# Block 1 of a two-block network with its residual kept features-on-partitions, norms applied late, and the mixers' steps in another order

## The chip, the cores and the metric

The kernel runs on one core of a Trainium2 chip. The metric is the device time of one execution in microseconds. Before the change it is 2187.68 us, the median of three runs (2178.97 to 2189.85).

## What is computed

One sequence of 256 tokens of 1024 features passes two blocks, all in float32. The change touches the first only (condensed here):

```python
def first_block(x, norm_mix, w_in, ...):
    for l in range(DEPTH):          # 2 layers
        h = rms_norm(x, norm_mix[l])
        x = x + hybrid_mixer(h, w_in[l], ...)
        h2 = rms_norm(x, norm_mlp[l])
        x = x + jnp.square(jax.nn.relu(h2 @ w_up[l])) @ w_down[l]
    return x

def hybrid_mixer(h, w_in_l, qn, kn, lb, onorm, w_sb_l, w_dsa_l, w_hg_l, w_out_l):
    (sq, sk, sv, dq, dk, dv, iq, ik, iw, hq, hf, hi, hg,
     g_sb, g_dsa, g_hg) = split(h @ w_in_l)
    y_sb = stick_breaking_attention(sq, sk, sv) @ w_sb_l
    y_dsa = dsa_attention(rope(rms_norm(dq, qn)), rope(rms_norm(dk, kn)), dv, rope(iq), rope(ik), iw) @ w_dsa_l
    o = hgrn2(hq, hf, hi, lb)
    y_hg = (rms_norm(o, onorm) * silu(hg)) @ w_hg_l
    return (sigmoid(g_sb) * y_sb + sigmoid(g_dsa) * y_dsa + sigmoid(g_hg) * y_hg) @ w_out_l
```

`rms_norm(x, g)` is x times the reciprocal root of the mean of its squares over the features (one number for each token), times a gain for each feature. The second block (a hyena layer, a grouped attention layer, and 16 experts behind each) is as before.

## The kernel before

Each engine has a program of its own, written out by hand, and waits on semaphores. Block 1 runs two layers; each has these stages on TensorE.

**Split products.** Every product of block 1 with a weight is made of three passes (`pe_passes`, L475 to L477): ScalarE rounds a weight piece to its high part w_hi (`act_hi`, L1359), GpSimd (in the MLP mostly VectorE) subtracts to get the low part w_lo (`lo_piece`, L1869), and the activations are split likewise into xT_hi and xT_lo. A piece is 1024 elements on 128 partitions. There are PIECES = 3 buffers for w_hi and for w_lo. SyncE fills a ring of 4 slots with 1.5 MB of weights each, three pieces (`Ring.load`, L140). PSUM is four pairs of banks (`Banks`).

**Norm.** x lies with tokens on partitions. ScalarE takes the squares (L1314), VectorE and ScalarE make rs (L1824, L1317, L1826), both scale x into xn (L1829, L1321), TensorE transposes (L461), both evict with the gain (L1839, L1331), then xT_hi (L1339) and xT_lo (L1849). This happens at the start of a layer and again ahead of w_up. All engines meet ahead of each layer.

**Mixers.** `pe_mixers` lists the order by hand: panels of w_in, either with features on partitions (`pe_split_T`: sq, sk, hq0 to hq2, gates g0 to g8; each piece 24 passes of 256 columns) or with tokens on partitions (`pe_split_rows`: sv, d0, d1 of 384 columns, d2 of 328, hi and hs of 256). Between them stand the steps of the three mixers: stick-breaking scores, weights and values of three groups of heads (`sb`), the dsa rows, their turn, index scores, logits and values, and the hgrn levels 128 to 1 (`pe_hg_big`, `pe_hg_small`), whose decays go VectorE (L2090, L2091), ScalarE (exponential), VectorE (L2093, L2094), TensorE, one level at a time. `act_mixers`, `dve_mixers` and `pool_mixers` list the same steps for their engines; each engine takes its list strictly in order.

**w_out and w_down** (`pe_sum_parts`, L816): tokens stationary, weights moving in 512 columns, 96 and 384 passes. `dve_added` (L2203) adds the sum into x. **w_up** (`pe_mlp`, L838): 768 passes of 256 columns, whose evictions make the squared relu in two halves, hid_hi and hid_lo.

```python
def pe_passes(pe, o, w, x, start, stop):
    pe.matmul(o, w[0], x[0], start=start, stop=False)
    pe.matmul(o, w[0], x[1], start=False, stop=False)
    return pe.matmul(o, w[1], x[0], start=False, stop=stop)
```

Of the kernel before, what the change touches and what calls it, by code (L numbers as in the profile page):

```python
# [194 lines left out]
class K:  # L195


    def __init__(self, nc, known, seen, ins, consts, out):
# [2690 lines left out]
```

## Time and profile before

| | |
|---|---|
| median of 3 runs | 2187.68 us |
| profiled execution: time, span | 2181.26 us, 2180.0 us |
| mean granted TensorE clock | 0.904 |
| busy: TensorE, VectorE, ScalarE, GpSimd | 78%, 35%, 30%, 15% |
| first pass of layer 1's mixers to first pass of w_out | 23.19 to 294.13 us |
| w_out, norm, first pass of w_up | 294.13 to 330.06 us |
| w_up, w_down | 330.06 to 423.66, to 513.42 us |
| the same for layer 2 | 526.17, 797.81, 833.11, to 1017.40 us |
| block 2 | from 1018.73 us |

Times are microseconds from the start of the span unless marked ns. The first block is a little under half of the time; the rest doesn't change. A row of a timeline gives start, duration, engine, line, operation, tiles (written <- read), and in brackets how long the engine was idle before it and who released it.

### The profile page before, as it was taken

What the parts mean: (1) busy time and instruction counts of PE and PEld (TensorE: products, weight loads), DVE (VectorE), ACT (ScalarE), POOL (GpSimd) and SP (SyncE); (2) the same over time, 40 slices, a digit from 0 to 9 for tenths busy, and PEclk for the clock granted to TensorE, in tenths of its full rate; (3) what the DMA queues carried; (4) which work ended last, traced back from release to release, by engine and by line L of the source; (5) the groups of instructions that cost most, each with busy time, mean ns of one, the idle gap of its engine ahead of it and who ended that gap; (6) DMA issues with size and microseconds to landing.
All of it is one profiled execution on the core that took longest, in us unless ns stands there. A gap on an engine that the chain in (4) does not pass through costs nothing.

```text
span 2180.0 us, 28493 instructions
## 1 busy us (share of the span) xinstructions
PE 1704.4 (78%) x12290; PEld 1285.9 (59%) x12290; DVE 769.8 (35%) x1165; ACT 647.6 (30%) x942; POOL 331.8 (15%) x201
## 2 busy tenths in 40 slices
PE   6878989998977998997999877647556877656464
PEld 6877869987876878985667544314223645323131
DVE  1474555643275555643533531101001542101011
ACT  4645535534644624533121211000001231000001
POOL 6654420003654620000000100000000000000000
PEclk9998999998998998998899988979787998889796
DMA  6323444544322434554413059999999138999996
GB/s 207 131 87 109 153 135 146 179 179 147 131 97 97 148 118 145 182 189 124 153 58 125 1 220 404 403 405 401 406 402 372 69 113 313 404 404 402 406 401 252
DMA packets 192389, 480.64 MB, mean 220 GB/s; under 512 B 6017, under 2 KB 86216, under 8 KB 192201
## 3 DMA queue, kind: packets, MB, share of 16 engines
q1 hardware_dynamic: 191049, 476.27, 59.0%
q0 software_dynamic: 800, 1.44, 0.3%
q8 instruction: 97, 1.59, 0.3%
q10 hardware_dynamic: 416, 1.11, 0.2%
q14 instruction: 27, 0.22, 0.0%
HBM read 477.76 MB, written 1.05 MB: 220 GB/s over the span
## 4 chain that ended last, share of the span: by engine, by line
PE 60%; DMA 19%; DVE 8%; ACT 6%; issue 3%; SPq 2%; POOL 1%; DVEq 0%; ACTq 0%; POOLq 0%
PE psum L475 10%; PE psum L476 10%; PE psum L477 10%; DMA more_ring<-in_exp_w_up 8%; DMA more_ring<-in_exp_w_down 8%; PE psum L1233 5%; PE psum L885 4%; PE psum L1254 3%; PE psum L1052 3%; DMA ring<-in_exp_w_up 3%; PE psum L568 2%; PE psum L900 2%; SPq L140 2%; PE psum L1216 1%; PE psum L1276 1%
## 5 line engine op out<-in xcount | busy, mean ns | idle before, releaser
L1359 ACT ACTIVATE w_hi<-ring 128x1024 fp32r<-128x1024 f32 (+3 forms) x268 | 264.8, 1002 | 348.4 <-PE psum L477 348.0
L475 PE MATMUL psum<-xT_hi,w_hi 128*128 128x256 f32 x1120 | 329.3, 294 | 46.3 <-issue 30.3
L476 PE MATMUL psum<-xT_lo,w_hi 128*128 128x256 f32 x1120 | 325.3, 290 | 0.0
L477 PE MATMUL psum<-xT_hi,w_lo 128*128 128x256 f32 x1120 | 324.7, 290 | 0.0
L1869 POOL TENSOR_TENSOR w_lo<-ring,w_hi 128x1024 fp32r<-128x1024 f32 (+3 forms) x130 | 287.8, 2232 | 155.5 <-ACT w_hi L1359 149.9
L475 PEld LDWEIGHTS psum<-xT_hi,w_hi 128*128 128x128 f32 x1120 | 223.8, 200 | 51.6 <-issue 48.0
L1869 DVE TENSOR_TENSOR w_lo<-ring,w_hi 128x1024 fp32r<-128x1024 f32 x138 | 169.1, 1226 | 189.5 <-ACT w_hi L1359 189.5
L476 PEld LDWEIGHTS psum<-xT_lo,w_hi 128*128 128x128 f32 x1120 | 224.2, 200 | 0.0
L477 PEld LDWEIGHTS psum<-xT_hi,w_lo 128*128 128x128 f32 x1120 | 223.6, 200 | 0.0
L1254 PE MATMUL psum<-more_ring,low 128*32 128x512 f32 x576 | 121.2, 796 | 119.7 <-DMA more_ring<-in_exp_w_down 78.4
L1233 PE MATMUL psum<-more_ring,xT 128*32 128x256 f32 x1920 | 161.0, 404 | 68.3 <-DMA more_ring<-in_exp_w_up 39.9
L1233 PEld LDWEIGHTS psum<-more_ring,xT 128*32 128x32 f32 x1920 | 85.4, 115 | 136.9 <-DMA more_ring<-in_exp_w_up 53.0
L1624 ACT ACTIVATE low<-psum 128x192 f32<-128x192 f32 (+1 forms) x40 | 15.3, 384 | 430.9 <-PE psum L1254 270.4
L1254 PEld LDWEIGHTS psum<-more_ring,low 128*32 128x32 f32 x576 | 29.3, 141 | 180.6 <-issue 180.6
L1233 PE MATMUL psum<-ring,xT 128*32 128x256 f32 x1152 | 91.8, 390 | 34.0 <-DMA ring<-in_exp_w_up 17.0
L475 PE MATMUL psum<-w_hi,xT_hi 128*128 128x384 f32 (+3 forms) x256 | 90.7, 354 | 28.0 <-POOL w_lo L1869 19.0
L2251 DVE COPY low<-psum 128x512 f32<-128x512 f32 (+1 forms) x10 | 6.4, 636 | 278.3 <-PE psum L1254 276.9
L475 PE MATMUL psum<-w_hi,hid_hi 128*128 128x512 f32 x256 | 101.3, 396 | 0.0
L476 PE MATMUL psum<-w_lo,hid_hi 128*128 128x512 f32 x256 | 101.2, 395 | 0.0
L477 PE MATMUL psum<-w_hi,hid_lo 128*128 128x512 f32 x256 | 101.2, 395 | 0.0
L885 PE MATMUL psum<-xT,ring 128*128 128x256 f32 x416 | 93.1, 386 | 0.3 <-DVE xT L1839 0.3
L1233 PEld LDWEIGHTS psum<-ring,xT 128*32 128x32 f32 x1152 | 51.9, 112 | 69.5 <-DMA ring<-in_exp_w_up 22.2
(356 smaller groups left out, 2531.3 us busy)
## 6 DMA issues: line engine op xcount, KB each, us to landing
more_ring<-in_exp_w_down SPq DMA_DIRECT2D x48, 1536.0 KB, 21.2
more_ring<-in_exp_w_gate SPq DMA_DIRECT2D x40, 1536.0 KB, 19.0
more_ring<-in_exp_w_up SPq DMA_DIRECT2D x40, 1536.0 KB, 19.1
ring<-in_w_in SPq DMA_DIRECT2D x26, 1536.0 KB, 6.5
ring<-in_exp_w_gate SPq DMA_DIRECT2D x24, 1536.0 KB, 19.5
ring<-in_exp_w_up SPq DMA_DIRECT2D x24, 1536.0 KB, 19.3
ring<-in_w_up SPq DMA_DIRECT2D x20, 1536.0 KB, 7.1
ring<-in_w_down SPq DMA_DIRECT2D x20, 1536.0 KB, 6.3
```

The costliest lines, as they stand in the source:

```text
L140: sp.dma_start(self.view(key), src.rearrange("(c p) n -> p c n", p=P)).then_inc(*self.landed[s].up(key, by=16))
L475: pe.matmul(o, w[0], x[0], start=start, stop=False)
L476: pe.matmul(o, w[0], x[1], start=False, stop=False)
L477: return pe.matmul(o, w[1], x[0], start=False, stop=stop)
L568: last = pe.matmul(o[:, q // 2, (q % 2) * T:(q % 2) * T + T], u[:, r, f * P:(f + 1) * P], oT[:, r, :], start=r == 0, stop=r == nrow - 1)
L885: last = pe.matmul(o[:, c // 2, (c % 2) * T:(c % 2) * T + T], u[:, d, c * P:(c + 1) * P], k.xT[:, d, :], start=d == 0, stop=d == ND - 1)
L900: last = pe.matmul(o[:, tt, 0:cols], k.xT[:, d, tt * P:(tt + 1) * P], u[:, d, :], start=d == 0, stop=d == ND - 1)
L1052: last = pe.matmul(pair[tt][:, h, :], k.mainT[:, at + r, tt * P:(tt + 1) * P], u[:, r, h * 512:(h + 1) * 512], start=n == 0 and r == 0, st ...
L1233: last = pe.matmul(o[32 * j:32 * j + 32, b, 0:256], k.xgT[:, r0 + r, 32 * e:32 * e + 32], u[:, r, j * 256:(j + 1) * 256], start=r0 + r == ...
L1254: last = pe.matmul(y[32 * e:32 * e + 32, b, :], k.ehidT[:, e, c, 32 * j:32 * j + 32], k.ring.view(("dn2", i, g, e, r0))[:, r, b * 512:(b + ...
L1359: a.activation(hi, u[:, r, c], ACT.Copy).then_inc(*k.whi.up(n))
L1869: eng.tensor_tensor(lo, u[:, r, c], hi.bitcast(F32), ALU.subtract).then_inc(*k.wlo(n).up(n))
```

## The change

- **Residual.** x is kept as xT, features on partitions; TensorE transposes it once at the start and once back (`pe_rows`) ahead of block 2. The old tile x holds mixT and scratch. The meetings between layers are gone.
- **Late norms.** Panels sv, d0, d1, d2 come first, from x times the gain without the norm (x2_hi by ScalarE L1420, x2_lo by VectorE L1980), and are scaled by rs when evicted (L1476). ScalarE squares x and TensorE sums the squares by a product with a constant (`pe_squares`, 8 passes); the root goes to rb (L1988, L1428, L2000). The other panels use xT_hi, xT_lo of the normed x (L2004, L1431, L2008). For the MLP the norm is applied to the result of w_down (x rb, L2455) before it is added (L2461).
- **w_out and w_down** are weights-stationary: 192 and 768 passes of 256 columns in a layer, weights loaded in slices of columns (rows of 1536 and 1024 bytes), and x is updated group by group of its 8 chunks (GROUPS: 3, 3, 1, 1).
- **Split buffers.** w_lo is written in place over the ring slot; w_hi has PIECES = 5 buffers.
- **Order.** The mixers' steps stand in another order on every engine; the hgrn arguments (`dve_hg_args`, L2272, L2273) are made up to two levels ahead of their use (`dve_hg_level`, L2281, L2282) in two buffers; branch 0 comes ahead of g6; branch 2 is evicted in quarters; the third stick-breaking values are evicted by ScalarE.

```diff
-PIECES = 3
+PIECES = 5
...
+        self.ring_lo = Room(nc, r.at).take("ring_lo", [P, SLOTS, SLOT], F32R)
...
+        self.mixT = self.x[:, :, :].rearrange("p a (b t) -> p (a b) t", t=T)
...
-        self.mixT = self.xT
...
+        self.w_hi = r.take("w_hi", [P, PIECES, D], F32R)
...
+        return hi, self.ring.view(unit, self.ring_lo)[:, a, b], self.ring.view(unit)[:, a, b]
...
+def pe_squares(k, stage, l):
+
+    pe, ps = k.nc.tensor, k.ps
+    o = ps.take(pe, "ss", stage, l)
+    for g, (c0, n) in enumerate(GROUPS):
+        pe.wait_ge(*k.x_squared.at(stage, l, g))
+        for j in range(n):
+            last = pe.matmul(o[:, 0, 0:T], k.negone[:, :], k.sqr[g][:, j, :], start=c0 + j == 0, stop=c0 + j == ND - 1)
+    last.then_inc(*ps.full("ss", stage, l).up("ss", stage, l))
+    if stage == "mlp":
+        ps.give("ss", stage, l)
+
+
...
-    pe_turned(k, ("mix", l))
-    T_("sq")
+        pe_panel_rows(k, l, name, k.xT_hi, k.xT_lo)
+
+    pe_panel_rows(k, l, "sv", k.x2_hi, k.x2_lo, "in")
+    pe_squares(k, "in", l)
+    pe_panel_rows(k, l, "d0", k.x2_hi, k.x2_lo)
+    pe_rstd(k, l)
+    pe_panel_rows(k, l, "d1", k.x2_hi, k.x2_lo)
+    pe_panel_rows(k, l, "d2", k.x2_hi, k.x2_lo)
+    T_("sq", "normed")
     T_("sk")
-    R_("sv")
+    T_("hq0")
     pe_sb_scores(k, l, 0)
-    R_("d0")
+    pe_dsa_turn(k, l)
+    T_("hq1")
     pe_sb_weights(k, l, 0)
+    pe_dsa_index(k, l, 0)
     pe_sb_scores(k, l, 1)
-    R_("d1")
+    T_("hq2")
     pe_sb_values(k, l, 0)
     pe_sb_weights(k, l, 1)
-    R_("d2")
+    pe_dsa_index(k, l, 1)
     pe_sb_scores(k, l, 2)
+    R_("hi")
     pe_sb_values(k, l, 1)
-    T_("hq0")
     pe_sb_weights(k, l, 2)
-    T_("hq1")
+    R_("hs")
     pe_sb_values(k, l, 2)
-    T_("hq2")
-    pe_dsa_turn(k, l)
-    pe_dsa_index(k, l, 0)
     T_("g0")
-    pe_dsa_index(k, l, 1)
     T_("g1")
     T_("g2")
     pe_dsa_logits(k, l, 0)
+    pe_dsa_logits(k, l, 1)
+    pe_hg_big(k, l, 128)
     T_("g3")
+    pe_hg_big(k, l, 64)
     pe_dsa_values(k, l, 0)
-    pe_dsa_logits(k, l, 1)
-    R_("hi")
+    T_("g4")
+    pe_hg_big(k, l, 32)
     pe_dsa_values(k, l, 1)
-    R_("hs")
-    pe_hg_big(k, l, 128)
-    T_("g4")
-    pe_hg_big(k, l, 64)
     T_("g5")
-    pe_hg_big(k, l, 32)
+    pe_hg_small(k, l, 0)
+    pe.wait_ge(*ps.act("sbv", l, 2).at("sbv", l, 2))
+    pe_branch(k, l, 0, 3, k.oT, 0)
+    pe_branch(k, l, 0, 3, k.oT, 1)
+    pe_hg_small(k, l, 1)
     T_("g6")
-    pe_hg_small(k, l, 0)
+    pe_hg_small(k, l, 2)
+    pe_hg_small(k, l, 3)
+    pe_hg_small(k, l, 4)
     T_("g7")
-    pe_hg_small(k, l, 1)
+    pe_hg_small(k, l, 5)
     T_("g8")
-    pe_hg_small(k, l, 2)
-    pe.wait_ge(*ps.dve("sbv", l, 2).at("sbv", l, 2))
-    pe_branch(k, l, 0, 3, k.oT, 0)
-    pe_hg_small(k, l, 3)
-    pe_branch(k, l, 0, 3, k.oT, 1)
-    pe_hg_small(k, l, 4)
-    pe_hg_small(k, l, 5)
+    pe_hg_values(k, l)
...
-    pe_sum_parts(k, l, "w_down", NF, k.hid_hi, k.hid_lo, hidden)
+    for c0, n in THREES:
+        pe_panel_T(k, l, f"o{c0}", n * P, k.xT_hi, k.xT_lo, "out" if c0 == 0 else None, c0 == 6)
+    for c0, n in UP_THREES:
+        pe_panel_T(k, l, f"u{c0}", n * P, k.x2_hi, k.x2_lo, "mlp" if c0 == 0 else None)
+        if c0 == 0:
+            pe_squares(k, "mlp", l)
+    for c0, n in THREES:
+        name = f"n{c0}"
+        o = ps.take(pe, name, l)
+        for r in range(DOWN_ROWS):
+            for c in range(n):
+                q = k.first[name, l] + r * n + c
+                whi, wlo, _ = k.piece(q)
+                pe.wait_ge(*k.wlo(q).at(q))
+                for d in range(ND):
+                    j = r * ND + d
+                    if c0 == 0 and c == 0 and (d == 0 or j % 3 == 0):
+                        pe.wait_ge(*k.hlo.at(l, j // 3))
+                    last = pe_passes(pe, spot(o, c, c0 == 6), (whi[:, d, :], wlo[:, d, :]),
+                                     (k.hid_hi[:, j, :], k.hid_lo[:, j, :]), j == 0 and (c0 == 6 or c != 1), j == NF - 1,
...
+def act_x_part(k, stage, l, g, gain):
+
+    a, (c0, n) = k.nc.scalar, GROUPS[g]
+    for c in range(c0, c0 + n):
+        a.wait_ge(*x_ready(k, stage, l, c))
+        a.activation(k.x2_hi[:, c, :], k.xT[:, c, :], ACT.Copy, scale=gain[:, c:c + 1]).then_inc(*k.xhi.up(stage, l, c))
+    a.activation(k.sqr[g], k.xT[:, c0:c0 + n, :], ACT.Square).then_inc(*k.x_squared.up(stage, l, g))
+
+
+def act_normed_parts(k, l):
+
+    a, gain = k.nc.scalar, k.gains("norm_mix", l)
+    a.wait_ge(*k.mean.at("in", l))
+    a.activation(k.rb[:, :], k.rb[:, :], ACT.Sqrt).then_inc(*k.root.up("in", l))
+    for c in range(ND):
+        a.wait_ge(*k.x_normed.at(l, c // 4))
+        a.activation(k.xT_hi[:, c, :], k.mixT[:, c, :], ACT.Copy, scale=gain[:, c:c + 1]).then_inc(*k.xhi.up("normed", l, c))
...
+        i = a.activation(dst[:, tt, :], ps.of(name, l)[:, tt, 0:n], ACT.Copy, scale=k.rs[:, tt:tt + 1])
...
-    act_hg_logf(k, l)
+    act_hs(k, l)
+    act_sb_values(k, l, 2)
+    act_hg_level(k, l, 128)
+    act_hg_level(k, l, 64)
     act_gate(k, l, 0)
-    act_dsa_index(k, l, 1)
     act_gate(k, l, 1)
     act_gate(k, l, 2)
     act_dsa_softmax(k, l, 0)
+    act_dsa_softmax(k, l, 1)
+    act_hg_level(k, l, 32)
     act_gate(k, l, 3)
+    act_hg_level(k, l, 16)
     act_dsa_weights(k, l, 0)
-    act_dsa_softmax(k, l, 1)
-    act_panel(k, l, "hi", k.hvg[:, :, 0:256])
+    act_gate(k, l, 4)
+    act_hg_level(k, l, 8)
     act_dsa_weights(k, l, 1)
-    act_hg_level(k, l, 128)
-    act_hs(k, l)
-    act_hg_level(k, l, 64)
-    act_gate(k, l, 4)
-    act_hg_level(k, l, 32)
     act_gate(k, l, 5)
-    act_hg_level(k, l, 16)
+    act_hg_level(k, l, 4)
+    act_hg_level(k, l, 2)
     act_gate(k, l, 6)
-    act_hg_level(k, l, 8)
+    act_hg_level(k, l, 1)
     act_gate(k, l, 7)
-    act_hg_level(k, l, 4)
     act_gate(k, l, 8)
-    act_hg_level(k, l, 2)
-    act_hg_level(k, l, 1)
...
+def dve_x_lo(k, stage, l, c, gain):
...
+    v.scalar_tensor_tensor(out=k.x2_lo[:, c, :], in0=k.xT[:, c, :], scalar=gain[:, c:c + 1], in1=k.x2_hi[:, c, :].bitcast(F32),
+                           op0=ALU.mult, op1=ALU.subtract).then_inc(*k.xlo.up(stage, l, c))
...
+            *k.x_normed.up(l, h))
+    for c in range(ND):
+        v.wait_ge(*k.xhi.at("normed", l, c))
+        v.scalar_tensor_tensor(out=k.xT_lo[:, c, :], in0=k.mixT[:, c, :], scalar=gain[:, c:c + 1], in1=k.xT_hi[:, c, :].bitcast(F32),
+                               op0=ALU.mult, op1=ALU.subtract).then_inc(*k.xlo.up("normed", l, c))
+        if c == 3:
+            v.wait_ge(*ps.full("ss", "in", l).at("rs", l))
+            v.tensor_copy(k.rs[:, 0:NT], ps.of("ss", "in", l)[:, 1, 0:NT * P:P]).then_inc(*ps.dve("ss", "in", l).up("ss", "in", l))
...
 def lo_piece(k, eng, n):
...
-    unit, (r, c), _, _ = k.pieces[n]
-    eng.wait_ge(*k.ring.got(unit))
-    if n >= PIECES:
-        s, event = k.done(n - PIECES)
-        eng.wait_ge(*s.at(*event))
     eng.wait_ge(*k.whi.at(n))
-    eng.tensor_tensor(lo, u[:, r, c], hi.bitcast(F32), ALU.subtract).then_inc(*k.wlo(n).up(n))
+    eng.tensor_tensor(lo, u, hi.bitcast(F32), ALU.subtract).then_inc(*k.wlo(n).up(n))
...
-        v.wait_ge(*k.mix_pool.at(l, f))
-        v.tensor_tensor(mix, mix, g, ALU.add).then_inc(*k.mix_dve.up(l, 2, f))
+    for s in range(4):
+        h, b = s // 2, s % 2
+        at = slice(2 * s, 2 * s + 2)
+        v.wait_ge(*(k.br_part.at(l, s) if s < 3 else k.ring.used.at("br", l, 2)))
+        g = k.gate[:, 2 * ND + 2 * s:2 * ND + 2 * s + 2, :]
+        i = v.tensor_tensor(g, tiles(ps.of("br", l, 2, h))[:, 2 * b:2 * b + 2, :], g, ALU.mult)
+        if b:
+            i.then_inc(*ps.dve("br", l, 2, h).up("br", l, 2, h))
+            v.wait_ge(*ps.dve("br", l, 2, h).at("br", l, 2, h))
+        else:
+            dve_step(k, i)
+            v.wait_ge(*k.mix_pool.at(l, h))
+        v.tensor_tensor(k.mixT[:, at, :], k.mixT[:, at, :], g, ALU.add).then_inc(*k.mix_dve.up(l, s))
+        if s:
+            low(s - 1)
+    low(3)
...
+
+    def branch(b, name, rows):
+        ring.load(sp, ("br", l, b), ins[name][l], rows, D)
+
+        if name == "g6":
+            branch(0, "w_br_sb", 3)
+    branch(1, "w_br_dsa", 3)
+    branch(2, "w_br_hgrn", 2)
+    for c0, n in THREES:
+        ring.load(sp, (f"o{c0}", l), ins["w_out"][l][:, c0 * P:(c0 + n) * P], ND, n * P)
+    for c0, n in UP_THREES:
+        ring.load(sp, (f"u{c0}", l), ins["w_up"][l][:, c0 * P:(c0 + n) * P], ND, n * P)
+    for c0, n in THREES:
+        for r in range(DOWN_ROWS):
+            ring.load(sp, (f"n{c0}", l, r), ins["w_down"][l][r * D:(r + 1) * D, c0 * P:(c0 + n) * P], ND, n * P)
+    sp.wait_ge(k.met.h, 4 * 2)
```

Three places where rows move. First VectorE at the start of a layer, before (xn, xT, xT_lo are the norm's; the rows from L1878 on are stick-breaking scores):

```order
L1824 TENSOR_SCALAR rs<-ss 128x2
L1826 RECIPROCAL rs<-rs 128x2
L1829 TENSOR_SCALAR xn<-x,rs 128x512 x2
L1839 TENSOR_SCALAR xT<-psum,par 128x256 x4
L1849 TENSOR_TENSOR xT_lo<-xT,xT_hi 128x1024 x2
L1878 SCALAR_TENSOR_TENSOR xn<-psum,xn 128x768
```

and now (L2473 evicts the turned x, L1980 is x2_lo, L2004 the normed x, L2090 the start of the dsa rows):

```order
L2473 COPY xT<-psum 128x1024 x2
L1980 SCALAR_TENSOR_TENSOR x_lo<-xT,par,x_hi 128x256 x8
L1988 TENSOR_SCALAR rb<-psum 128x256
L2000 RECIPROCAL rb<-rb 128x256
L2004 TENSOR_TENSOR x<-xT,rb 128x1024 x2
L2008 SCALAR_TENSOR_TENSOR xT_lo<-x,par,xT_hi 128x256 x4
L2012 COPY rs<-psum 128x2
L2008 SCALAR_TENSOR_TENSOR xT_lo<-x,par,xT_hi 128x256 x4
L2090 TENSOR_TENSOR big_86<-dsa 128x896
```

The chain of the norm that stood alone is now behind the eviction of x and beside four panels of work, and the dsa rows come right behind it. Second, ScalarE around the first dsa values, before (L1448 softmax, L1359 w_hi, L1470 a gate, L1458 the turned weights):

```order
L1448 ACT_TABLE_LOAD
L1448 ACTIVATE xn,small<-xn,small 128x128 x6
L1359 ACTIVATE w_hi<-ring 128x512 x3
L1470 ACT_TABLE_LOAD
L1470 ACTIVATE gate<-psum 128x768
L1458 ACTIVATE big_84<-psum 128x768
```

and now (L1552 softmax, L1601 a level's exponential, L1442 w_hi, L1575 a gate, L1563 the turned weights):

```order
L1552 ACT_TABLE_LOAD
L1552 ACTIVATE xn,small<-xn,small 128x128 x6
L1552 ACTIVATE x,small<-x,small 128x256 x6
L1601 ACTIVATE gate<-gate 128x1024
L1442 ACTIVATE w_hi<-ring 128x1024 x3
L1575 ACT_TABLE_LOAD
L1575 ACTIVATE gate<-psum 128x768
L1601 ACT_TABLE_LOAD
L1601 ACTIVATE gate<-gate 128x1024
L1563 ACTIVATE big_86<-psum 128x768
```

Both softmaxes and two exponentials of the levels now stand ahead of L1563. Third, VectorE at the levels 32 and 16, before:

```order
L2090 TENSOR_TENSOR gate<-hbT 128x16x32
L2091 TENSOR_TENSOR gate<-hbT 128x16x32
L2093 TENSOR_TENSOR gate<-gate,hqT 128x16x32
L2094 TENSOR_TENSOR gate<-gate,hkT 128x16x32
L2103 COPY att<-psum 32x4x32 x4
L2090 TENSOR_TENSOR gate<-hbT 128x32x16
L2091 TENSOR_TENSOR gate<-hbT 128x32x16
L2093 TENSOR_TENSOR gate<-gate,hqT 128x32x16
L2094 TENSOR_TENSOR gate<-gate,hkT 128x32x16
```

and now (L2208 evicts the turned dsa weights):

```order
L2281 TENSOR_TENSOR gate<-gate,hqT 128x16x32
L2282 TENSOR_TENSOR gate<-gate,hkT 128x16x32
L2291 COPY att<-psum 64x4x64 x2
L2272 TENSOR_TENSOR gate<-hbT 128x32x16
L2273 TENSOR_TENSOR gate<-hbT 128x32x16
L2208 COPY sqT<-psum 64x3x128 x2
L2281 TENSOR_TENSOR gate<-gate,hqT 128x32x16
L2282 TENSOR_TENSOR gate<-gate,hkT 128x32x16
```

L2272 and L2273 of a level now stand an eviction or more ahead of its L2281 and L2282, whose exponential was waited for at once before.

## Rows read from the trace of the kernel before

**Rows 1.** The page: its head, and the chain that ended last by engine.
```profile
span 2180.0 us, 28493 instructions
...
PE 60%; DMA 19%; DVE 8%; ACT 6%; issue 3%; SPq 2%; POOL 1%; DVEq 0%; ACTq 0%; POOLq 0%
```

**Rows 2.** Windows: stretch, us; PE, PEld, DVE, ACT, POOL busy (instructions); PEclk, DMA share, GB/s.
```profile
24.00:294.00 270.00, 231.76 (x1970) 214.92 (x1969) 133.71 (x218) 140.39 (x176) 147.88 (x80) 0.93 0.35 118
330.00:424.00 94.00, 93.94 (x770) 93.92 (x771) 56.09 (x52) 47.26 (x52) 0.00 (x0) 0.98 0.49 163
```

**Rows 3.** Timeline: the first or last passes of the stages, and the DMA behind block 1.
```profile
23.19 0.55 PE L475 MATMUL psum<-xT_hi,w_hi 128*128 128x256 f32 x1 [3.78 <-DVE xT_lo L1849]
...
294.13 0.77 PE L475 MATMUL psum<-w_hi,xT_hi 128*128 128x512 f32 x1 [4.49 <-DVE xT_lo L1849]
...
318.06 0.39 PE L477 MATMUL psum<-w_hi,xT_lo 128*128 128x512 f32 x1
...
330.06 0.55 PE L475 MATMUL psum<-xT_hi,w_hi 128*128 128x256 f32 x1 [3.32 <-DVE xT_lo L1849]
...
423.66 0.40 PE L475 MATMUL psum<-w_hi,hid_hi 128*128 128x512 f32 x1
...
513.02 0.40 PE L477 MATMUL psum<-w_hi,hid_lo 128*128 128x512 f32 x1
...
526.17 0.55 PE L475 MATMUL psum<-xT_hi,w_hi 128*128 128x256 f32 x1 [3.73 <-DVE xT_lo L1849]
...
797.81 0.77 PE L475 MATMUL psum<-w_hi,xT_hi 128*128 128x512 f32 x1 [4.46 <-DVE xT_lo L1849]
...
833.11 0.55 PE L475 MATMUL psum<-xT_hi,w_hi 128*128 128x256 f32 x1 [3.33 <-DVE xT_lo L1849]
...
1017.00 0.40 PE L477 MATMUL psum<-w_hi,hid_lo 128*128 128x512 f32 x1
...
1018.73 0.37 SPq L2774 DMA_DIRECT2D mem<-in_mem  x1
```

**Rows 4.** Waits of PE in layer 1's mixers (24 to 294 us): us, times, longest.
```profile
PE psum L475 <- issue: 14.4, 5, 6.2
PE psum L475 <- POOL w_lo L1869: 10.1, 5, 4.3
PE psum L666 <- ACT big L1458: 3.2, 2, 2.3
```

**Rows 5.** Timeline: PE passes of 256 columns back to back; the chain's longest fp32 piece.
```profile
32.00 0.28 PE L477 MATMUL psum<-xT_hi,w_lo 128*128 128x256 f32 x1
32.12 0.28 PE L475 MATMUL psum<-xT_hi,w_hi 128*128 128x256 f32 x1
...
1124.78 62.41 PE psum L885 x288
```

**Rows 6.** Timeline: the dsa rows on DVE, beside POOL's low parts.
```profile
98.69 7.55 POOL L1869 TENSOR_TENSOR w_lo<-ring,w_hi 128x1024 fp32r<-128x1024 f32 x3 [7.06 <-ACT w_hi L1359]
...
99.08 2.59 DVE L1929 TENSOR_TENSOR dsa<-dsa,qkg 128x384 f32<-128x384 f32 x1
101.59 2.39 DVE L1930 TENSOR_TENSOR dsa<-dsa,qkg 128x64 f32<-128x64 f32 x1
...
106.58 0.21 DVE L1930 TENSOR_TENSOR dsa<-dsa,qkg 128x64 f32<-128x64 f32 x1
...
116.73 0.63 DVE L1947 COPY big<-dsa 128x128 f32<-128x128 f32 x4
```

**Rows 7.** Groups by line and shape: busy us, mean ns | idle before. And a DMA row of the page.
```profile
L1359 ACT ACTIVATE w_hi<-ring 128x1024 fp32r<-128x1024 f32 x220 | 230.3, 1057 | 304.9 <-PE psum L477 304.6
L1869 POOL TENSOR_TENSOR w_lo<-ring,w_hi 128x1024 fp32r<-128x1024 f32 x82 | 206.0, 2532 | 90.6 <-ACT w_hi L1359 85.1 <-PE psum L477 5.5
L1470 ACT ACT_TABLE_LOAD x14 | 18.0, 1283 | 0.2
...
ring<-in_w_up SPq DMA_DIRECT2D x20, 1536.0 KB, 7.1
```

More of the change, by code:

```diff
@@ new lines, in pe_first, with spot @@
+def pe_first(k):
+    pe, ps = k.nc.tensor, k.ps
+    for h in range(2):
+        o = ps.take(pe, "turn0", h)
+        for j in range(4):
+            for tt in range(NT):
+                last = pe.transpose(o[:, j // 2, (j % 2) * T + tt * P:(j % 2) * T + tt * P + P],
+                                    k.x[:, tt, (4 * h + j) * P:(4 * h + j + 1) * P], k.ident[:, :])
+        last.then_inc(*ps.full("turn0", h).up("turn0", h))
+        ps.give("turn0", h)
+def spot(o, c, apart=False):
+    return o[:, c, 0:T] if apart else o[:, c // 2, (c % 2) * T:(c % 2) * T + T]
@@ L484, in pe_split_T, with pe_rstd, pe_panel_T @@
+def pe_rstd(k, l):
+    pe, ps = k.nc.tensor, k.ps
+    pe.wait_ge(*k.rstd.at("in", l))
+    o = ps.of("ss", "in", l)
+    for tt in range(NT):
+        last = pe.transpose(o[:, 1, tt * P:(tt + 1) * P], k.rb[:, tt * P:(tt + 1) * P], k.ident[:, :])
+    last.then_inc(*ps.full("ss", "in", l).up("rs", l))
+    ps.give("ss", "in", l)
+def pe_panel_T(k, l, name, n, hi, lo, stage=None, apart=False):
+    pe, ps = k.nc.tensor, k.ps
     o = ps.take(pe, name, l)
@@ L496, in pe_split_T, with pe_panel_rows @@
     ps.give(name, l)
-def pe_split_rows(k, l, name):
+def pe_panel_rows(k, l, name, hi, lo, stage=None):
     pe, ps = k.nc.tensor, k.ps
@@ L870, in meet, with pe_rows @@
+def pe_rows(k):
+    pe, ps = k.nc.tensor, k.ps
+    for tt in range(NT):
+        o = ps.take(pe, "rows", tt)
+        for c in range(ND):
+            if tt == 0:
+                pe.wait_ge(*x_ready(k, "in", DEPTH, c))
+            last = pe.transpose(o[:, c // 4, (c % 4) * P:(c % 4 + 1) * P], k.xT[:, c, tt * P:(tt + 1) * P], k.ident[:, :])
+        last.then_inc(*ps.full("rows", tt).up("rows", tt))
+        ps.give("rows", tt)
 def meet(k, eng, n):
@@ L1580, in act_mlp @@
 def act_mlp(k, l):
     a, ps = k.nc.scalar, k.ps
-    q = k.first["w_out", l]
-    for j in range(ND - 1):
-        act_hi(k, q + j + PIECES)
-    def added(a, tt):
-        a.wait_ge(*ps.dve("w_out", l, tt).at("w_out", l, tt))
-    act_normed(k, ("mlp", l), k.x, added)
-    act_hi(k, q + ND - 1 + PIECES)
-    act_turned(k, ("mlp", l), k.gains("norm_mlp", l))
-    act_split_x(k, "mlp", l, ("mlp", l))
-    q = k.first["w_up", l]
-    last = k.first["w_down", l] + NF - 1
+    q = k.first["o0", l]
@@ L2582, in pool_refill @@
         q = k.first[name, l] + j + PIECES
-        if q < k.first["w_out", l]:
+        if q < k.first["o0", l]:
             lo_piece(k, k.nc.gpsimd, q)
```

666 lines of the change are left out of this document (374 added, 292 removed).

## The prediction

> **What bounds the kernel now.** I read the page first: 60% of the chain that ended last is TensorE, and the rest is spread [rows 1]. So the time is what TensorE has to do plus the holes in its row, and each has to be found stage by stage. Block 1 ends at 1018.73 us of 2180.0, where a DMA of block 2 starts [rows 3]; the rest is not touched, and I price it at nothing.
>
> The windows separate two kinds of stage [rows 2]. In w_up TensorE is busy 93.94 of 94.00 us: only fewer or cheaper passes help there. In the mixers it is busy 231.76 of 270.00 us at a granted clock of 0.93: waits and clock are to be had. The timeline gives the stage borders [rows 3]. Layer 1's mixers last from 23.19 to 294.13, 270.9 us; layer 2's from 526.17 to 797.81, 271.6 us. From the last pass of w_out at 318.06 to the first of w_up at 330.06 a norm stands alone on the path, and another from the last pass of w_down at 513.02 to 526.17. The list of waits says what holds TensorE in the mixers [rows 4]: 10.1 us for GpSimd's low parts, 3.2 us for a turned softmax weight, and 14.4 us under "issue", where the profile knows no releaser and the banks of PSUM are my guess.
>
> Passes of 256 columns follow each other by 0.12 us [rows 5]. Counted pass by pass, with what lies beyond the warm pitch of each shape set aside, a layer's mixers hold 218.0 us of work, 40.3 us of holes and 12.6 us of slow clock (low level, 1.2 GHz, mostly right behind a hole); the sum is the 270.9 us. The window's own row puts the holes at 270.00 - 231.76 = 38.2 us [rows 2], which agrees.
>
> **The change, part by part**, against the profiled execution of 2181.26 us, which lies 6.4 us under the median of 2187.68 us; the difference is then taken from the median.
>
> *Start.* TensorE's first pass waits for a norm and comes at 23.19 [rows 3]. Now x only has to be turned, evicted and split. I take -2 us; bounds 0 and -4, the length of the wait in that row's bracket (3.78).
>
> *Mixers.* Work: 218.0 us stay. The squares add 8 fp32 passes of 256 columns; 288 such take 62.41 us [rows 5], so 8 x 0.217 = 1.7 us, and two transposes for rs 0.3 us: 220.0 us. The order is a hand-written list, so I walked TensorE's new list against the others, with 1.06 us for a high part, 2.5 us for a low part by GpSimd, 1.28 us for a table load [rows 7]. These holes are left in each layer:
> - 1.7 us in d1: GpSimd's low part of its first pieces comes behind ScalarE's eight xT_hi.
> - 5.9 us at the dsa turn. sv, d0, d1, d2, squares and the hole above end at 36.1 us from the stage's start, sq at 44.8. ScalarE's root for the dsa rows stands behind a high part whose buffer comes free with sq, so VectorE's rows start at 46.4 and need 19.5 us, as they take now beside GpSimd (97.89 to the last of the four copies from 116.73 [rows 6]): 65.9. TensorE is there at 62.9, and waits 3.0; then 2.9 for ScalarE's eviction of dT, behind the first scores' exponential and three table loads. If every row waits for GpSimd it is 8.4, if none, 2.9.
> - 1.5 us at hq2 (a bank that ScalarE frees), 5.4 us at the third stick-breaking weights (the chain of their scores over ScalarE and VectorE).
> - 5.0 and 3.7 us at the two dsa values: the turned weights are evicted behind a level's exponential, three high parts, a gate, a second exponential and two table loads: 1.06 + 3.2 + 1.3 + 0.8 + 1.3 + 1.1 = 8.7 us, of which 3.7 lie beside TensorE's work.
> - 2.3 us at the end: skT, and branch 2's last quarter before w_out (4.49 now [rows 3]).
>
> Sum 25.5 us, where 40.3 stood. What goes with them: the waits on two levels in turn, on w_lo buffers, and the norm's place. Slow clock in the same ratio: 12.6 x 25.5 / 40.3 = 8.0. So 220.0 + 25.5 + 8.0 = 253.5 us, -17.4 and -18.1: **-35.5 us**. Bounds: no hole gives 220, all of them stay gives 273.
>
> *w_out and the norm behind it.* Now 294.13 to 330.06 and 797.81 to 833.11: 35.9 and 35.3 us [rows 3]. Then 192 x 0.12 = 23.0 us of passes and 0.3 us for the last chunk, since w_up starts on chunk 0 from x without its norm while the last is being added: -12.6 and -12.0: **-24.6 us**. The cover of the add is w_up's own 21 passes ahead of its use of chunk 7, 2.5 us against about 1 us of add, high and low part. w_up now loses 93.60 - 768 x 0.12 = 1.4 us after the hole; twice that goes: **-2.8 us**. The squares in w_up cost 2 x 1.7: **+3.5 us**.
>
> *w_down.* 384 passes of 512 columns take 423.66 to 513.42, 89.8 us, 0.234 each [rows 3]; 768 of 256 columns at 0.12 are 92.2 us: **+4.9 us** for two layers. The Trainium skill, page "TensorE: Matmul & The Clock Gate", section "Back-to-back issue gap", gives a warm gap of N/2.4 + 2.5 ns for a single pass; two of 256 columns would then cost 218 ns where one of 512 costs 216, and as an estimate from that page w_down would lose 0.8 us a layer and not 2.4. The rows have 240 for two and 234 for one, and I go by them. Column slices shorten the DMA's rows to 1536 bytes; a unit of three pieces lands in 7.1 us now [rows 7] and is used up in 72 x 0.12 = 8.6 us, with four slots ahead: price 0, and if slices took twice 7.1 us, w_up and w_down would lose 5.6 us a unit over 40 units, which I hold for unlikely since rows of such length already come in the panels sv to d1.
>
> *Layer border.* From the end of w_down at 513.42 to 526.17, 12.8 us, plus the meeting, to nothing but 0.1: **-12.8 us**. *End of block 1.* Now the DMA of block 2 comes 1.3 us behind the last pass; then an add, 16 transposes back and their evictions stand before it, about 4.6 us: **+3.3 us** (bounds 1 and 7).
>
> Sum: -2 - 35.5 - 24.6 - 2.8 + 3.5 + 4.9 - 12.8 + 3.3 = **-66 us**: 2115 us for the profiled execution, **2122 us** for the median.
>
> **Rivals.**
> *A. The mixers nearly lose their holes.* The levels are now two ahead, and my walk may be too hard on ScalarE's list, since five high-part buffers let it run ahead. Mixers of 232 us instead of 253.5 give 2122 - 43 = 2079 us. For it: 12.6 us of slow clock hang on the holes. Against it: ScalarE still has 140.39 us of work in strict order [rows 2].
> *B. Half of the mixers' gain and a little more goes.* The level arguments and the split run on VectorE beside GpSimd, and each ScalarE item behind a wait delays the high parts. Holes of 38 us and 10 us clock: 268 us a layer: 2151 us.
> *C. The waits come back in full* and the transposes at the end cost 7: mixers 276 us, 2171 us. This is "the change only removes two norms".
> *D. Slower: VectorE is locked out by GpSimd.* In the rows a 384-column product takes 2.59 us beside GpSimd's low parts, and a 64-column one 2.39 us where the same takes 0.21 us at 106.58 [rows 6]: it waited for a whole low part of 2.5 us. The change adds VectorE instructions with two SBUF inputs on the new path: 16 low parts, 2 norm products, and 32 of levels and dsa rows moved under GpSimd's busy time. The Trainium skill, page "SBUF — State Buffer", section "Who interferes with whom", calls this an exclusive lock of a shared port pair; the trace agrees (2.39 against 0.21). If each of 22 such instructions a layer waited 2.5 us and TensorE behind it, that is 55 us, of which I let 8 lie beside TensorE's work and in the turn's wait above: 2122 + 2 x 47 = 2216 us. It turns slower beyond +33 us a layer, 13 full waits on TensorE's path. Against it: I find about one lock for each low part of GpSimd in these rows, and 147.88 us of GpSimd work in 270 [rows 2].
>
> **How the numbers follow.** Forecast 0.55, A 0.20, B 0.14, C 0.06, D 0.05. The forecast's own bounds (start 2, turn 3 a layer, slow clock 5 a layer, end 4) give 2100 to 2146. The range reaches through A's centre and past B's: **2076 to 2160**, which leaves out the outer part of A, C and D, 2 in 10. About 0.5% (11 us) is what a measurement of this kernel tells from no change: all of the forecast, A, B and a third of C are faster by more: **0.91**; the rest of C **0.04**; D **0.05**.
>
> **What would show it.** The holes before w_up and before the second layer's first pass must be gone: under 1 us each. The mixers' stage, first pass to first pass of w_out, must last 245 to 262 us with holes of 20 to 32 us, and the list of TensorE's waits must name ScalarE (turned weights, dT) ahead of GpSimd. w_down must take 92 us. Passes at 0.11 us instead of 0.12 would speak for the gap that the Trainium skill gives. The dsa rows on VectorE must last about 20 us; 30 or more speaks for D. I am wrong if the mixers come out under 240 or over 268 us, or if w_up or w_down, now sliced, show TensorE waiting for a DMA.

## The result, and the profile after

The changed kernel takes 2166.79 us, the median of 5 runs (2163.03 to 2172.17); beside it the kernel before took 2184.5 us (5 runs, 2178.97 to 2189.85). The ratio is 0.9921, 95% interval 0.9892 to 0.9950: faster by 0.8%, 18 us, where 66 were forecast and the range ended at 2160. The profiled executions are at 2170.9 and 2180.0 us of span; block 2, the same program in both, took 1165.4 and 1161.3 us in them, so 13.2 us of gain in block 1 show as 9.1.

The page of the changed kernel: span and chain, where VectorE has risen from 8 to 13% [rows 1].

```profile
span 2170.9 us, 30250 instructions
...
PE 59%; DMA 19%; DVE 13%; ACT 4%; SPq 2%; issue 2%; DVEq 0%; ACTq 0%
```

Windows of the changed kernel, columns as in [rows 2]: layer 1's mixers, w_out, w_up, w_down.

```profile
18.40:294.60 276.20, 232.91 (x1990) 217.35 (x1990) 165.96 (x237) 149.11 (x199) 155.01 (x82) 0.93 0.36 122
294.70:322.20 27.50, 27.00 (x192) 26.41 (x193) 16.29 (x22) 11.38 (x16) 0.00 (x0) 0.84 0.43 142
322.30:419.80 97.50, 95.62 (x786) 95.00 (x785) 60.37 (x58) 50.78 (x57) 2.18 (x4) 0.98 0.56 173
419.90:510.30 90.40, 90.40 (x770) 90.40 (x769) 43.62 (x44) 38.20 (x44) 5.53 (x4) 1.00 0.55 188
```

A hole is a stretch in which TensorE stands idle. w_down has none and runs at full clock, as forecast; w_out runs at 0.84 of the clock. TensorE's waits in layer 1's mixers of the changed kernel, 18 to 295 us:

```profile
PE psum L755 <- ACT big L1563: 14.2, 2, 9.2
PE psum L683 <- DVE big L2118: 8.8, 1, 8.8
PE psum L621 <- DVE xn L2031: 7.5, 2, 4.5
PE psum L506 <- DVE hvg L2325: 6.1, 1, 6.1
PE psum L506 <- DVE xT_lo L2062: 3.8, 1, 3.8
```

GpSimd's 10.1 us and the 14.4 us of "issue" [rows 4] are gone from the list. VectorE and ScalarE stand there instead: 43.1 us of holes in all behind the first pass (layer 1), against 40.3 before and 25.5 forecast. The stages, from the first pass of each in the timeline:

| | before, both layers | forecast | measured |
|---|---|---|---|
| start | 23.19 | -2 | -4.8 |
| mixers | 270.9 + 271.6 | -35.5 | **+9.6** (276.3 + 275.8) |
| w_out with the norm behind it | 35.9 + 35.3 | -24.6 | -16.0 (27.6 + 27.6) |
| w_up | 93.6 + 94.5 | +0.7 | +7.1 (97.6 + 97.6) |
| w_down | 89.8 + 89.8 | +4.9 | +1.4 (90.5 + 90.5) |
| layer border | 12.8 | -12.8 | -12.8 |
| end of block 1 | 1.3 | +3.3 | +2.4 |
| sum | | -66 | -13.1 |

So 45 of the 53 us that are missing lie in the mixers. There the dsa rows on VectorE show the cause of one of the two largest holes. VectorE of the changed kernel, the first products of the rows:

```profile
67.00 4.60 DVE L2097 TENSOR_TENSOR dsa<-dsa,small 128x448 f32<-128x448 f32 x2
71.63 2.65 DVE L2100 TENSOR_TENSOR dsa<-dsa,qkg 128x384 f32<-128x384 f32 x1
74.20 0.21 DVE L2101 TENSOR_TENSOR dsa<-dsa,qkg 128x64 f32<-128x64 f32 x1
74.34 0.55 DVE L2100 TENSOR_TENSOR dsa<-dsa,qkg 128x384 f32<-128x384 f32 x1
```

and GpSimd and TensorE there:

```profile
40.84 33.02 POOL L2019 TENSOR_TENSOR ring_lo<-ring,w_hi 128x768 fp32r<-128x768 f32 x15 [6.85 <-ACT w_hi L1442]
...
75.61 4.83 POOL L2019 TENSOR_TENSOR ring_lo<-ring,w_hi 128x1024 fp32r<-128x1024 f32 x2
...
92.33 0.90 PE L683 MATMUL psum<-ident,dsa 128*128 128x128 f32 x3 [8.77 <-DVE big L2118]
```

GpSimd makes 15 low parts without a pause. The same product takes 2.65 us beside them and 0.55 in the moment when GpSimd makes none (73.82 to 75.61 us). The rows last from 67.0 to 92.3, 25.3 us, and TensorE waits 8.77 us for them.

### The profile page after: what moved, and what is told of

The parts are those of the page before. It is cut to its first block, busy times and chain, and to the rows that moved or that the text cites. A ratio compares the mean times of both kernels' runs of the same rounds, so it can differ in the third digit from the quotient of the medians.

```text
span 2170.9 us, 30250 instructions
## 1 busy us (share of the span) xinstructions
PE 1706.8 (79%) x13286; PEld 1336.6 (62%) x13286; DVE 835.4 (38%) x1210; ACT 645.1 (30%) x961; POOL 339.6 (16%) x202
## 4 chain that ended last, share of the span: by engine, by line
PE 59%; DMA 19%; DVE 13%; ACT 4%; SPq 2%; issue 2%; DVEq 0%; ACTq 0%
PE psum L506 9%; PE psum L508 9%; PE psum L507 9%; DMA more_ring<-in_exp_w_down 8%; DMA more_ring<-in_exp_w_up 7%; PE psum L1310 5%; PE psum L962 4%; PE psum L1331 3%; PE psum L1129 3%; DMA ring<-in_exp_w_up 3%; PE psum L977 2%; SPq L142 2%; PE psum L655 2%; PE psum L1293 1%; PE psum L1353 1%
## 5 line engine op out<-in xcount | busy, mean ns | idle before, releaser
L1442 ACT ACTIVATE w_hi<-ring 128x1024 fp32r<-128x1024 f32 (+3 forms) x268 | 265.0, 1002 | 326.4 <-PE psum L508 317.6
L2019 POOL TENSOR_TENSOR ring_lo<-ring,w_hi 128x1024 fp32r<-128x1024 f32 (+3 forms) x134 | 295.4, 2232 | 353.0 <-ACT w_hi L1442 352.9
L506 PE MATMUL psum<-xT_hi,w_hi 128*128 128x256 f32 x736 | 218.3, 297 | 24.5 <-DVE hvg L2325 14.4
L2019 DVE TENSOR_TENSOR ring_lo<-ring,w_hi 128x1024 fp32r<-128x1024 f32 x134 | 163.6, 1226 | 160.8 <-ACT w_hi L1442 160.7
L508 PE MATMUL psum<-xT_hi,ring_lo 128*128 128x256 f32 x736 | 214.0, 291 | 0.3 <-issue 0.3
L506 PE MATMUL psum<-x_hi,w_hi 128*128 128x256 f32 x512 | 145.5, 284 | 3.8 <-DVE x_lo L1980 3.8
L508 PEld LDWEIGHTS psum<-xT_hi,ring_lo 128*128 128x128 f32 x736 | 147.5, 200 | 0.0
L508 PE MATMUL psum<-x_hi,ring_lo 128*128 128x256 f32 x512 | 145.2, 284 | 0.0
L508 PE MATMUL psum<-hid_hi,ring_lo 128*128 128x256 f32 x512 | 143.9, 281 | 0.0
L507 PE MATMUL psum<-x_lo,w_hi 128*128 128x256 f32 x512 | 143.8, 281 | 0.0
L506 PE MATMUL psum<-hid_hi,w_hi 128*128 128x256 f32 x512 | 143.4, 280 | 0.0
L507 PE MATMUL psum<-hid_lo,w_hi 128*128 128x256 f32 x512 | 142.3, 278 | 0.0
L1310 PE MATMUL psum<-ring,xT 128*32 128x256 f32 x1152 | 93.6, 395 | 38.6 <-DMA ring<-in_exp_w_up 17.2
L2473 DVE COPY low<-psum 128x512 f32<-128x512 f32 (+1 forms) x10 | 6.4, 636 | 278.9 <-PE psum L1331 277.5
```

Of the source, the lines that this page charges most:

```text
L506: pe.matmul(o, w[0], x[0], start=start, stop=False, skip_group_check=shared)
L507: pe.matmul(o, w[0], x[1], start=False, stop=False, skip_group_check=shared)
L508: return pe.matmul(o, w[1], x[0], start=False, stop=stop, skip_group_check=shared)
L1310: last = pe.matmul(o[32 * j:32 * j + 32, b, 0:256], k.xgT[:, r0 + r, 32 * e:32 * e + 32], u[:, r, j * 256:(j + 1) * 256], start=r0 + r == ...
L1442: a.activation(hi, u, ACT.Copy).then_inc(*k.whi.up(n))
L2019: eng.tensor_tensor(lo, u, hi.bitcast(F32), ALU.subtract).then_inc(*k.wlo(n).up(n))
```

## The experiments

All ratios are to the kernel before, run on the same chip; the changed kernel's is 0.9921 (0.9892 to 0.9950). Differences from the changed kernel are of medians, taken on several chips; by the ratios they come out within 2 us of what is given. Holes and windows are those of the one profiled execution of each kernel, in layer 1.

**1. GpSimd makes no low parts.** The part left out: the third pass of the mixers' products takes w_hi again.

```diff
 def lo_piece(k, eng, n):
+    if eng is k.nc.gpsimd:
+        eng.memset(k.idle2[:, n:n + 1], 0.0).then_inc(*k.wlo(n).up(n))
+        return
```

> The changed kernel, but GpSimd makes no low parts: where it made one it sets one element, and TensorE takes the high part a second time (the third pass of the mixers' products is not the reference's). Lock theory (VectorE is held up by GpSimd's low parts): the dsa rows on VectorE last 9 us instead of 25.3, the hole at the dsa turn falls from 8.8 to under 3.5 us, the one at the gates from 6.1 to 0, the first dsa values from 9.2 to under 5; the mixers' stage falls from 276 to about 256 us and the time by 35 to 45 us. Order theory (ScalarE's list sets the holes): the rows get shorter but the holes stay over 35 us a layer, and the time falls by under 12 us.

Measured 2118.32 us, ratio 0.9703 (0.9683 to 0.9724): 48 us less than the changed kernel. The rows last 6.3 us, and the mixers 256.9 instead of 276.3. In the mixers VectorE was busy for 104.50 us instead of 165.96, with the same program, and TensorE's clock was 0.96 instead of 0.93:

```profile
17.20:274.00 256.80, 229.35 (x2002) 214.22 (x2002) 104.50 (x242) 150.85 (x203) 17.06 (x82) 0.96 0.39 131
```

So 61.5 us of VectorE's "busy" time in a layer was waiting. The time fell by a little more than the lock theory's 35 to 45 us. Yet not every hole went: 27.5 us stayed in layer 1. 10.2 us of them are for the turned dsa weights (5.4 us of it for the first, where under 5 had been expected), which stand behind other work in ScalarE's list, and 4.3 us for ScalarE's dT came in behind the dsa turn.

**2. Low parts in quarters.** `lo_piece` on GpSimd issues four subtractions of a quarter each.

> The changed kernel with each low part of GpSimd made by four instructions of a quarter each. Lock theory: VectorE waits for a quarter (0.7 us) and not for a whole low part (2.4 us), the dsa rows last about 13 us, the mixers' stage 260 to 266 us, and the time falls by 20 to 30 us. Rival (GpSimd's own throughput): four starts make GpSimd slower, TensorE starts to wait for low parts, and the time falls by under 5 us or rises.

Measured 2174.9 us, 0.9958 (0.9942 to 0.9973): 8 us slower than the changed kernel, with intervals that just overlap. The lock theory's numbers failed, and the rival's range was met. VectorE and GpSimd of this kernel, at the start of the dsa rows and at the end of the dsa selection:

```profile
54.37 25.36 POOL L2026 TENSOR_TENSOR ring_lo<-ring,w_hi 128x164 fp32r<-128x164 f32 x38
...
61.73 18.95 DVE L2098 TENSOR_TENSOR big<-dsa 128x896 f32<-128x896 f32 x1 [17.77 <-ACT dsa L1476]
...
79.64 1.09 POOL L2811 TENSOR_TENSOR idle<-idle 128x1 f32<-128x1 f32 x1
...
151.22 27.74 POOL L2026 TENSOR_TENSOR ring_lo<-ring,w_hi 128x256 fp32r<-128x256 f32 x40
...
157.89 21.16 DVE L2176 TENSOR_SCALAR x<-x 128x128 f32<-128x128 f32 x1
```

The square of the dsa rows, 1.2 us by itself, lasted 18.95 us and ended 1.0 us behind the last of GpSimd's short instructions (79.73). The scaling in the selection, 0.3 us by itself, lasted 21.16 us and ended 0.1 us behind the last of 40 (178.96). Neither got in between two of them. Elsewhere an instruction waited about 0.5 us (a 64-column product of the rows took 0.75 us for 0.21), near the quarter that was expected. The second case stands ahead of the hole at the gates, which grew from 6.1 to 11.9 us; the one at the dsa turn shrank from 8.8 to 6.3 all the same. The rival's mechanism is there too: GpSimd was busy for 410.2 us of the whole execution instead of 339.6, and TensorE waited 5.3 us for its low parts. What each cost wasn't measured apart. Short instructions behind each other can be worse for the other engine than long ones.

**3. Three places.** ScalarE's turn moves like TensorE's, and level 8 behind the second weights like level 16 behind the first.

```diff
-    pe_dsa_turn(k, l)
     T_("hq1")
+    pe_dsa_turn(k, l)
...
-    dve_dsa_select(k, l)
     dve_hs(k, l)
+    dve_dsa_select(k, l)
...
-    act_hg_level(k, l, 16)
     act_dsa_weights(k, l, 0)
+    act_hg_level(k, l, 16)
```

> The changed kernel with three steps moved by one place: the dsa turn behind hq1 (TensorE, ScalarE), VectorE's hs ahead of the dsa selection, ScalarE's turned dsa weights ahead of the exponentials of levels 16 and 8. If each hole is set by its place in a list: the holes of 8.8, 6.1, 9.2 and 5.0 us become 0, 0, 3.3 and 2.6, the stage 255 us, and the time falls by 35 to 45 us. Rival (the same chains are late wherever they stand): half of it or more comes back as waits at the stick-breaking weights and the levels, and the time falls by under 18 us.

Measured 2123.95 us, 0.9732 (0.9707 to 0.9756): 43 us less than the changed kernel, and about what the prediction had promised for the change. Waits of this kernel in layer 1's mixers:

```profile
PE psum L755 <- ACT big L1563: 5.9, 2, 3.4
PE psum L777 <- DVE gate L2282: 4.8, 1, 4.8
PE psum L506 <- DVE xT_lo L2062: 3.8, 1, 3.8
PE psum L683 <- DVE big L2118: 3.3, 1, 3.3
```

14.2 us became 5.9, 8.8 became 3.3, and of the 6.1 us at the gates 4.8 moved on to level 128 (L777), which is made behind the selection.

**4 and 5. Two of the places alone** (the turn; the turned weights).

> The changed kernel with only the dsa turn moved behind hq1 on TensorE and ScalarE. With all three places moved the hole at the turn went from 8.8 to 3.3 + 0.9 us. If the holes are independent, this kernel gains 4.5 us a layer and some clock: the time falls by 9 to 12 us against the changed kernel. If the later chains depended on it, under 4 or over 18 us.

> The changed kernel with only ScalarE's turned dsa weights moved ahead of the exponentials of levels 16 and 8. The holes of 9.2 and 5.0 us become 3.4 and 2.4: 8.4 us a layer, and the time falls by 17 to 22 us against the changed kernel. Rival: the two exponentials then come late for TensorE's next level, and half comes back: under 11 us.

Measured 2151.39 us, 0.9849 (0.9825 to 0.9874), and 2144.86 us, 0.9822 (0.9800 to 0.9845): 15 and 22 us less than the changed kernel, the first between the two cases, the second as expected. The hole of the turn was 3.34 us, but the one at the gates grew to 8.22; with the weights moved 9.2 and 5.0 us became 3.15 and 2.44. Of the 43 us of all three places 6 would be left for the third, if they add up; it wasn't run alone.

**6. Both: no low parts on GpSimd, three places.**

> GpSimd's low parts left out (the third pass takes the high part again) and the three places moved. If the two address the same holes, the time falls by 55 to 65 us against the changed kernel (2166.8), little more than by either (43 and 48). If they are independent causes, by 80 to 92 us.

Measured 2091.07 us, 0.9569 (0.9546 to 0.9593): 76 us less than the changed kernel, between the two cases and nearer to independent ones (48 + 43 = 91).

**7. The kernel before without low parts on GpSimd.**

> The kernel before with GpSimd's low parts left out in the same way. If the change made the lock costlier (low parts in long runs behind each other, the dsa rows behind them), the kernel before gains far less than the 48 us of the changed one: 10 to 25 us, most of it the 10 us for which TensorE waited for low parts. If both orders pay the same, it gains 40 us or more.

Measured 2109.06 us, 0.9649 (0.9626 to 0.9672): 76 us less than the kernel before. My theory that the change made this costlier fell as far as the time goes: the kernel before paid more. VectorE's waiting did grow with the change: its busy time in the mixers was 134.60 us in the kernel before and 93.05 in this one, 41.6 us of waiting where the changed kernel had 61.5. But the kernel before also waited for the low parts themselves. Waits of this one in the mixers, 22 to 257 us:

```profile
PE psum L475 <- DVE xT_lo L1849: 5.0, 2, 3.4
PE psum L666 <- ACT big L1458: 3.2, 2, 2.3
PE psum L475 <- POOL w_lo L1870: 2.3, 2, 2.0
...
PE psum L475 <- issue: 0.2, 1, 0.2
```

and its window:

```profile
22.80:256.90 234.10, 222.59 (x1972) 207.77 (x1972) 93.05 (x218) 140.15 (x176) 16.35 (x79) 0.98 0.42 136
```

The 14.4 us under "issue" went with GpSimd's low parts; banks of PSUM, which I had guessed, were not the cause. The mixers took 234.2 us (22.75 to 256.99) where the changed kernel took 256.9 in experiment 1. So without GpSimd's load the new order is the slower one by 22.7 us a layer: 27.5 us of holes against 11.5, 3.6 us for squares and rs, and a clock of 0.96 against 0.98. The experiment takes away the lock and the wait for the low parts together; how the 76 us divide between them wasn't measured.

**8. PIECES = 3 in the changed kernel.**

> The changed kernel with PIECES = 3, so that high parts run at most three pieces ahead as before. If the depth is what took away the kernel before's waits for low parts and its holes under issue (25 us a layer), they come back at least in part: TensorE waits for POOL's ring_lo 8 us or more a layer and the time rises by 15 us or more. Rival: the in-place low part alone took them away, and five buffers only make GpSimd's low parts run in longer rows beside the dsa rows: the time stays within 5 us or falls.

Measured 2151.73 us, 0.9851 (0.9837 to 0.9864): 15 us *less* than with five buffers. TensorE does wait for GpSimd again (3.7, 5.0 and 0.9 us), but GpSimd now pauses between low parts, and VectorE gets in: it is busy for 149.28 us (18.40 to 289.60 us) instead of 165.96. GpSimd of this kernel:

```profile
53.14 1.60 POOL L2019 TENSOR_TENSOR ring_lo<-ring,w_hi 128x656 fp32r<-128x656 f32 x1 [0.47 <-ACT w_hi L1442]
55.22 1.61 POOL L2019 TENSOR_TENSOR ring_lo<-ring,w_hi 128x656 fp32r<-128x656 f32 x1 [0.48 <-ACT w_hi L1442]
57.03 1.61 POOL L2019 TENSOR_TENSOR ring_lo<-ring,w_hi 128x656 fp32r<-128x656 f32 x1 [0.20 <-ACT w_hi L1442]
```

The hole at the turn is 4.77 us instead of 8.77, the one at the gates is gone, and at w_out 0.3, 0.9 and 1.0 us stand instead of 3.85. So the first theory was right that the depth had taken away waits for low parts (9.7 us of them are back), and its time was wrong: the deeper split buffers were a loss.

**9. Squares in the rounded format.** `negone` and the squares are taken as the same type as w_hi.

> The changed kernel with the squares and the constant in the rounded format of the split products, so that the eight sums of squares take one pass each. If an fp32 product costs two passes of 0.21 us (two records each in the trace) the squares take 1.0 us instead of 3.3 four times, and the time falls by 9 us. Rival (TensorE waits there for the mean's root anyway): it waits at the two transposes of rs instead, and the time falls by under 4 us.

Measured 2161.63 us, 0.9897 (0.9869 to 0.9925): 5 us less, between the two cases, with intervals that overlap the changed kernel's; in the profiles block 1 ends 7.8 us earlier (997.74 and 1005.51), and 1.4 us of the gain come back as a wait for a low part of GpSimd in d1.

**10 to 12. Together.** Three places, squares, levels 128 and 64 ahead of the selection, and the sum of branches 0 and 1 on VectorE; then with PIECES = 3; and the five buffers with the sum left on GpSimd.

> The three places moved, the squares in the rounded format, the levels 128 and 64 on VectorE ahead of the dsa selection, and the sum of branches 0 and 1 on VectorE and not on GpSimd. Against the three places alone (2124): squares -5 to -8, levels up to -9.6 (the hole of 4.8 us at level 128), the sum up to -6 (the hole of 3.85 us ahead of w_out, of which 0.95 stayed when GpSimd made no low parts). Sum if the holes are set where they stand: 2100 to 2106 us, ratio 0.962 to 0.966. Rival (VectorE is by now the slow one, each step moved ahead makes another late): over 2114 us.

> The version with five edits (2118.5, ratio 0.970) with PIECES = 3. PIECES = 3 alone took 15 us off the changed kernel. Gap theory (VectorE gets in only where GpSimd pauses, and three buffers make it pause after each low part): VectorE's later items gain too, and the time falls by 5 to 12 us to about 2108. Rival (the places have already taken what the pauses gave, and TensorE's waits for low parts of 3.7 and 5.0 us come in): the same or up to 8 us slower.

> The version with five edits, but the sum of branches 0 and 1 left on GpSimd as in the changed kernel. The hole ahead of w_out is 3.85 us again and not 3.1 in two: 1 to 3 us slower than 2118.5, which this may not tell apart; if VectorE was overloaded by the two sums, 2 to 6 us faster.

Measured 2118.53 us, 0.9699 (0.9683 to 0.9715), so the rival: 5 us off the three places, not 18 to 24. The hole at level 128 went, and 4.2 us stood at the softmax's logits instead, which VectorE now makes later. With PIECES = 3 it was 2108.42 us, **0.9647** (0.9632 to 0.9661), 58 us under the changed kernel and 77 under the kernel before, the fastest by its median that computes the reference. With the sum on GpSimd 2118.51 us, 0.9690 (0.9674 to 0.9706): no difference. These last steps are less sure than their medians look. The first of the three versions spread from 2106.22 to 2121.13 us over five executions, and its profile is of the fastest: there block 1 ends at 945.6 us, 12.4 us earlier than with the three places alone (958.0), and as early as with PIECES = 3 (945.4). So no profile shows where the 10 us between these two medians lie.

## Why the prediction was wrong

**The step that failed** is the walk over the mixers' holes, "Sum 25.5 us, where 40.3 stood". It gave 43.1. By its own places:

| | forecast | measured |
|---|---|---|
| d1 | 1.7 | 0 |
| dsa turn | 3.0 + 2.9 | 8.8 |
| hq2 | 1.5 | 0.4 |
| stick-breaking weights | 5.4 | 3.0 + 4.5 |
| gates | none | 6.1 |
| dsa values | 5.0 + 3.7 | 9.2 + 5.0 |
| end, with g7's 1.5 | 2.3 | 6.1 |

The slow clock took more too. Of the 276.3 us, 220.0 are the forecast's work, 1.6 more squares, 43.1 holes, and the 11.6 us that are left are an estimate of the slow clock, for which 8.0 had been forecast.

Two things were mis-sized. First, VectorE beside GpSimd: I took 19.5 us for the dsa rows, as they stood in the kernel before, though five buffers let GpSimd run without pause; they took 25.3. TensorE's hole behind them, 8.8 us, is near the 8.4 that the prediction gave for the case in which every row waits. The selection's 0.3 us instructions took 2.3, and an argument of level 16 2.8, which ScalarE, and behind it the turned weights, waited for 3.7 us:

```profile
160.76 2.34 DVE L2168 TENSOR_SCALAR x<-x 128x128 f32<-128x128 f32 x1
...
167.80 0.29 DVE L2168 TENSOR_SCALAR x<-x 128x256 f32<-128x256 f32 x1
...
196.03 2.82 DVE L2273 TENSOR_TENSOR gate<-hbT 128x512 f32<-128x512 f32 x1
...
198.89 1.06 ACT L1601 ACTIVATE gate<-gate 128x1024 f32<-128x1024 f32 x1 [3.70 <-DVE gate L2273]
199.85 0.79 ACT L1563 ACTIVATE big<-psum 128x768 f32<-128x768 f32 x1
```

Experiment 1 shows the size: -48 us. This is the mechanism of rival D, which I priced at the extreme of 55 us a layer and then left out of the forecast; it was there at about half its size. That the change still came out faster fits with experiment 7, where the kernel before gained even more without GpSimd's low parts, though there its waits for the low parts themselves are in the sum. Rival B, "half of the mixers' gain and a little more goes", named the direction, but its 268 us were still too low for 276. By its numbers rival C came nearest, with 276 us and 2171, at a chance of 0.06. Its reason was that the waits come back, and the two largest of [rows 4], 24.5 us, did not: other holes of that size stood in their place, so the match is luck. The end of block 1 took 3.7 us and not its 7.

The Trainium skill's rule ("SBUF — State Buffer", "Who interferes with whom"), that the loser blocks until the other ends, agrees with 2.65 against 0.55 us. A VectorE instruction with one SBUF input waited too (the scaling in the selection, 2.34 us), and two missed every gap in a row of short instructions (18.95 and 21.16 us in experiment 2). I had expected neither.

Second, the order. I walked the new order against itself and took its holes as left over from the old one. Experiments 3 to 5 show that three steps moved by one place hold 43 us, and experiment 7 that the old order had 16.0 us fewer holes in layer 1 once GpSimd is out of the way. The two causes overlap in part: together they gave 76 us and not 91 (experiment 6). "What goes with them: the waits on two levels in turn" was right for the levels, which do not show in the list of waits, and two exponentials ahead of the turned weights were the greater part of their price: 14.2 us of holes instead of 3.2, and 5.6 with the weights first (experiment 5).

**Squares.** 8 x 0.217 = 1.7 us were 3.3, four times: 6 us more. I took records of the trace for instructions. The 288 records in 62.41 us [rows 5] are 144 products: the program issues 208 at L885 and the trace has 416 records of them, as it has 64 for the 32 of the squares. An fp32 product of 256 columns costs 0.43 us where a split pass costs 0.12.

**w_out** took 27.6 us and not 23.3. I had given w_up its restart at the low clock and w_out none, though the hole ahead of it stayed (3.85 us); some 33 of its passes follow each other by 0.21 us instead of 0.12. **w_up** has, beside the squares, a hole of 1.9 us: the last chunk's add (0.41 us) stands on VectorE behind a low part of 1.23 that itself waits for ScalarE's high part, so that x2_lo is there 4.5 us behind w_up's first pass, and my cover was 2.5.

**Right** were the norms: both stand-alone chains, 318 to 330 and 513 to 526, are gone to within 0.1 us at the border. **w_down** lost 0.7 us a layer and not 2.4: 90.46 / 768 = 0.118 us a pass. As an estimate from the Trainium skill's gap ("TensorE: Matmul & The Clock Gate", "Back-to-back issue gap") the difference is 384 x 2.5 ns = 1.0 us a layer (the prediction's 0.8 came of rounding), and a pass 109 ns. The measured 0.7 us is near the first, and the measured 118 ns is above the second. Column slices cost nothing: no wait of TensorE for a DMA.

## What to carry to other kernels

When an engine's durations are taken from a trace for a new order, ask who ran beside it there: a VectorE instruction's row here was 0.3 or 2.5 us long by what GpSimd did. A deeper buffer that lets a helper engine (GpSimd here) run without pauses can cost the engine beside it more than it saves: 15 us here. And a list by hand is worth walking hole by hole after the change: three steps moved by one place gave 43 us, more than twice the 18 of the whole change.
